# Query and key projections copied through a staging tile and two transfers in a decoder layer; forgetting values of four token tiles per bank

## The diff under test

A `qn` or `fqk` group is copied (and scaled) by one VectorE operation on 128 partitions into one of two staging tiles, and SyncE sends its upper and lower 64 rows to the two heads' tiles in two DMA transfers. The copy of group m waits for the two transfers of group m-2, and the first score tile of a unit waits for the transfers instead of the copies. `fv` comes in 4 groups per head pair instead of 16: four token tiles side by side in one bank, one copy. In the tail the banks are taken in the order in which the last two merge rounds release them, with a wait for each; the output projection waits for the merged tokens that it reads; `vn` has 6 tiles instead of 3; the load of `UP1` waits until all 16 transposes have landed; the load of the final gain stands behind the transposes. Context lines are cut, and hunks that only declare a semaphore, list the banks (`tail_banks = merge_banks(30) + merge_banks(31)`, that is 6, 7, 1, 2, 3, 4, 5, 0) or repeat a bank's index are left out.

```diff
@@ -390,8 +390,8 @@
         for tg in range(4):
...
                 G.append((('fqk', p, tg, w), [MM] * 8))
-        for i in range(16):
-            G.append((('fv', p, i), [0.057] * 8))
+        for i in range(4):
+            G.append((('fv', p, i), [0.057] * 32))
@@ -449,7 +449,7 @@
         c = costs.pop(0)
...
             f.groups.pop(0)
-            if kind[0] == 'fv' and kind[2] == 15:
+            if kind[0] == 'fv' and kind[2] == 3:
                 steps.append(('free', 'FOX%d' % kind[1]))
@@ -558,6 +558,9 @@
                 imp_add_no[a[0]] = len(imp_add_no) + 1
...
+
+    staged = [n for n, gr in enumerate(agroups) if gr['kind'][0] in ('qn', 'fqk')]
+    stage_no = {n: m for m, n in enumerate(staged)}
     holder = {}
@@ -695,6 +699,7 @@
         cbias2 = cv.alloc([2], F32)
...
         rstd = cv.alloc([16], F32)
+        staging = [RG[:, (cv.off - 64 - 1024) // 2:(cv.off - 64) // 2], identf[:, 0:256].bitcast(BF16)]
         topkV = topkVC[:, 0:256].rearrange('p (a b) -> p a b', a=8)
@@ -734,7 +739,8 @@
         vT = uT
...
         gmlp = cv3.alloc([1024], F32)
-        vn = [cv3.alloc([1024], BF16) for _ in range(3)]
+        NVN = 6
+        vn = [cv3.alloc([1024], BF16) for _ in range(NVN)]
         cv4 = Carver(32768 + 65536)
@@ -777,7 +784,7 @@
                 return valued, stage[6]
...
             if kind == 'FOX':
-                return filled, gat['fv', j, 15] + 1
+                return filled, gat['fv', j, 3] + 1
             if kind == 'MG':
@@ -787,6 +794,13 @@
             if kind == 'UP':
...
+
+        def final_step(kind):
+            return 31 if kind[0] == 'fv' else 7 if kind[0] in ('qn', 'fqk', 'mg') else 0
+
+        def landed(kind):
+            m = stage_no[gat[kind]]
+            return staged_in[m % 2], 32 * (m // 2 + 1)
@@ -868,13 +882,15 @@
                 if u['kind'] == 'fox':
                     w.wait_ge(aug_in[u['p']], 256)
-                    w.wait_ge(taken, max([gat['fqk', u['p'], t_, 1] for t_ in range(tg + 1)] + [gat['fqk', u['p'], tg, 0]]) + 1)
+                    for t_ in range(tg + 1):
+                        for s in range(2):
+                            w.wait_ge(*landed(('fqk', u['p'], t_, s)))
                     return
...
                     w.wait_ge(qxb_in, 64)
-                    w.wait_ge(taken, gat['qn', hl // 2, tg] + 1)
+                    w.wait_ge(*landed(('qn', hl // 2, tg)))
                 else:
@@ -891,7 +907,7 @@
...
                 if u['kind'] == 'fox':
-                    w.wait_ge(taken, gat['fv', u['p'], 4 * u['tg'] + 3] + 1)
+                    w.wait_ge(taken, gat['fv', u['p'], u['tg']] + 1)
                     if u['p'] == 1:
@@ -987,20 +1003,21 @@
                 if k == 0:
...
                 if kind[0] in ('qn', 'fqk', 'fv', 'mg'):
-                    cols = 512
+                    o, cols, kk = 0, 512, k
                     if kind[0] == 'qn':
...
                     elif kind[0] == 'fv':
-                        cols = 128
-                        lhsT, rhs = uT[:, k, token_rows(kind[2])], weights('FOX%d' % kind[1], 8)[:, k, 256:384]
+
+                        cols, kk, o = 128, k % 8, k // 8 * 128
+                        lhsT, rhs = uT[:, kk, token_rows(4 * kind[2] + k // 8)], weights('FOX%d' % kind[1], 8)[:, kk, 256:384]
                     else:
...
                         lhsT, rhs = weights('MG0', 8)[:, k, 256 * kind[1]:256 * kind[1] + 128], uT[:, k, 0:512]
-                    i = pe.matmul(out=banks[bank][:, 0:cols], lhsT=lhsT, rhs=rhs, start=k == 0, stop=k == 7)
-                    if k == 7:
+                    i = pe.matmul(out=banks[bank][:, o:o + cols], lhsT=lhsT, rhs=rhs, start=kk == 0, stop=kk == 7, skip_group_check=kind[0] == 'fv')
+                    if k == final_step(kind):
                         i.then_inc(merge_mm if kind[0] == 'mg' else filled, 1)
@@ -1074,10 +1091,14 @@
                 product(bD, 512, 4, lambda k: sbr[:, 4 + k, cb:cb + 128], lambda k: oT[:, 4 + k, token_group(tg)], merge_mm)
             for q, (kind, *a) in enumerate(tail):
-                bank = q % 8
+                bank = tail_banks[q % 8]
                 if q < 8:
-                    w.wait_ge(sig_set, 64)
-                    w.wait_ge(merged, 96)
+
+                    n, s = 30 + q // 4, q % 4
+                    if s < 2:
+                        w.wait_ge(sig_set, 2 * n + s + 1)
+                    else:
+                        w.wait_ge(merged, 3 * n + s - 1)
                 elif q - 8 in resid_no:
@@ -1086,6 +1107,7 @@
                     i, j = a
...
                     w.wait_ge(*loaded('OUT%d' % j))
+                    w.wait_ge(merged, 3 * (28 + i // 4) + 3)
                     product(bank, 512, 8, lambda k: yT[:, k, token_rows(i)], lambda k: so[:, k, :], tail_mm)
@@ -1190,7 +1212,7 @@
                     w.wait_ge(tail_mm, q + 1)
...
                     w.wait_ge(squared, 32)
-                    act.activation(out=sAB[a[2] % 2], in_=banks[q % 8][:, :], func=AF.Relu).then_inc(relu_set, 1)
+                    act.activation(out=sAB[a[2] % 2], in_=banks[tail_banks[q % 8]][:, :], func=AF.Relu).then_inc(relu_set, 1)
                 elif len(a[0]) == 2:
@@ -1340,12 +1362,15 @@
                     step.inc(dve.tensor_copy(out=a123[0], in_=cneg))
...
                     dve.tensor_tensor(out=r1, in0=cneg, in1=a123[0], op=ALU.subtract).then_inc(taken, 1)
-                elif kind[0] == 'qn':
-                    halves(bank, qnB[2 * kind[1]:2 * kind[1] + 2], kind[2], 0.125, 0, taken)
-                elif kind[0] == 'fqk':
-                    halves(bank, (FQ, FK)[kind[3]][kind[1]], kind[2], (0.125, 1.0)[kind[3]], 0, taken)
+                elif kind[0] in ('qn', 'fqk'):
+                    m = stage_no[n]
+                    w.wait_ge(staged_in[m % 2], 32 * (m // 2))
+                    if kind[0] == 'qn' or kind[3] == 0:
+                        dve.tensor_scalar(out=staging[m % 2], in0=banks[bank][:, :], scalar1=0.125, scalar2=None, op0=ALU.mult).then_inc(taken, 1)
+                    else:
+                        dve.tensor_copy(out=staging[m % 2], in_=banks[bank][:, :]).then_inc(taken, 1)
                 elif kind[0] == 'fv':
-                    dve.tensor_copy(out=FV[kind[1]][:, kind[2], :, 0:64], in_=banks[bank][:, 0:128].rearrange('p (g d) -> p g d', g=2)).then_inc(taken, 1)
+                    dve.tensor_copy(out=FV[kind[1]][:, 4 * kind[2]:4 * kind[2] + 4, :, 0:64], in_=banks[bank][:, :].rearrange('p (i g d) -> p i g d', i=4, g=2)).then_inc(taken, 1)
                 elif kind[0] == 'rows':
@@ -1369,7 +1394,7 @@
                     importance(units[a[0]])
...
                     top_step(*a)
-                elif kind == 'fill' and (a[1] == 7 or agroups[a[0]]['kind'][0] in ('sums', 'rows', 'ot')):
+                elif kind == 'fill' and a[1] == final_step(agroups[a[0]]['kind']):
                     fill_end(a[0])
@@ -1402,9 +1427,9 @@
             def v_scale(i):
...
                 w.wait_ge(rstd_set, i + 1)
-                if i >= 3:
-                    w.wait_ge(vt_in[i - 3], 16)
-                dve.scalar_tensor_tensor(out=vn[i % 3], in0=h[:, i, :], scalar=hst[3][:, i, 0:1], in1=gmlp, op0=ALU.mult, op1=ALU.mult).then_inc(vn_set, 1)
+                if i >= NVN:
+                    w.wait_ge(vt_in[i - NVN], 16)
+                dve.scalar_tensor_tensor(out=vn[i % NVN], in0=h[:, i, :], scalar=hst[3][:, i, 0:1], in1=gmlp, op0=ALU.mult, op1=ALU.mult).then_inc(vn_set, 1)
@@ -1452,6 +1477,9 @@
                 pos = STREAM.index(name)
...
                     w.wait_ge(*done_with(STREAM[pos - NSLOT]))
+                if name == 'UP1':
+
+                    w.wait_ge(vt_in[15], 16)
                 for n, (c0, c1) in enumerate(PIECES.get(name, [(0, 4096)])):
@@ -1553,6 +1581,13 @@
                     w.wait_ge(taken, a[0] + 1)
...
                         sp.dma_start(out=QN[g][hl][64:96, token_group(tg)], in_=QN[g][0][64:96, token_group(tg)]).then_inc(sel_in[g][tg - 2], 16)
+                elif kind == 'fill' and a[0] in stage_no and a[1] == 7:
+                    of = agroups[a[0]]['kind']
+                    m = stage_no[a[0]]
+                    to = qnB[2 * of[1]:2 * of[1] + 2] if of[0] == 'qn' else (FQ, FK)[of[3]][of[1]]
+                    w.wait_ge(taken, a[0] + 1)
+                    for a_ in range(2):
+                        sp.dma_start(out=to[a_][0:64, token_group(of[2])], in_=staging[m % 2][a_ * 64:(a_ + 1) * 64, :]).then_inc(staged_in[m % 2], 16)
                 elif kind == 'aug':
@@ -1577,10 +1612,9 @@
             sp.dma_start(out=gmlp, in_=gmlp_d).then_inc(gmlp_in, 16)
...
                 w.wait_ge(vn_set, i + 1)
-                sp.dma_start(out=vT[:, :, token_rows(i)], in_=vn[i % 3], transpose=True).then_inc(vt_in[i], 16)
-                if i == 13:
-                    w.wait_ge(tail_mm, 32)
-                    sp.dma_start(out=gfin, in_=gfin_d).then_inc(gfin_in, 16)
```

(7 more changed lines are left out.)

## What the kernel has to compute

```python
u = rms_norm(x, norm_mix)
q_n, kc, vc, ks, vs, kw, vw, gate_n, q_f, k_f, v_f, f_l = split(u @ w_in)
o_n = nsa_attention(q_n, ...)             # 8 heads of 64: compressed, selected and sliding-window branches, gated
csum = cumsum(log_sigmoid(f_l + bias))    # forgetting attention, 8 heads of 64
s = q_f @ k_f.T * 64 ** -0.5 + csum[t] - csum[s]
o_f = softmax(where(s_pos <= t_pos, s, -inf)) @ v_f
g_a, g_b = split(sigmoid(u @ w_merge_gate + b_merge_gate))
h = x + (g_a * (o_n @ w_branch_nsa) + g_b * (o_f @ w_branch_fox)) @ w_out
h = h + square(relu(rms_norm(h, norm_mlp) @ w_up)) @ w_down     # w_up 1024x4096
out = rms_norm(h, norm_final)
```

## Baseline

| | before |
|---|---|
| time, median of 3 executions | 1178.72 us (1177.71 to 1247.04) |
| profiled execution: its time | 1177.3 us |
| profiled execution: span of the slowest core | 1175.8 us (the eight cores: 1171.1 to 1175.8) |
| mean granted TensorE clock per core | 0.991 to 0.996 |
| PE busy in the span | 1121.5 us (95%) |
| DVE busy | 652.3 us (55%) |
| ACT busy | 612.1 us (52%) |
| POOL busy | 73.0 us (6%) |
| chain that ended last, by engine | PE 86%, DMA 6%, DVE 3%, issue 2%, ACT 2% |

### Profiler output for the unedited kernel

How to read it: one execution, slowest core, us unless ns; L and a number is a source line. 1 busy time by engine, 2 the same in 40 slices (tenths; PEclk the granted TensorE clock), 3 DMA queues, 4 the chain that set the end, 5 groups by cost and what they waited for, 6 DMA issues and landing times.

```text
span 1175.8 us, 25362 instructions; the slowest of 8 cores (1171.1 to 1175.8 us)
## 1 busy us (share of the span) xinstructions
PE 1121.5 (95%) x8607; PEld 605.4 (51%) x8607; DVE 652.3 (55%) x1482; ACT 612.1 (52%) x1248; POOL 73.0 (6%) x136
## 2 busy tenths in 40 slices
PE   2998999999999999999999999999999999999997
PEld 1555665676575757644444444444444444444443
DVE  1555767655545455633443476556556564747477
ACT  4755888899999999932222254321111212030354
POOL 1000222222110000000000000000000000000000
PEclk9998999999999999999999999999999999999999
DMA  9963000002011015172041165511111111111034
GB/s 195 205 155 58 5 10 10 6 7 43 11 17 27 3 21 100 29 248 75 1 72 36 41 113 92 115 36 37 37 37 36 36 37 37 37 36 36 1 123 164
DMA packets 36123, 70.04 MB, mean 60 GB/s; under 512 B 21312, under 2 KB 22080, under 8 KB 32032
## 3 DMA queue, kind: packets, MB, share of 16 engines
q0 software_dynamic: 5184, 34.15, 16.5%
q1 hardware_dynamic: 30816, 34.28, 10.1%
HBM read 89.38 MB, written 8.39 MB: 83 GB/s over the span
## 4 chain that ended last, share of the span: by engine, by line
PE 86%; DMA 6%; DVE 3%; issue 2%; ACT 2%; DVEq 0%; POOL 0%; SPq 0%; ACTq 0%; POOLq 0%
PE bank L808 55%; PE bank L959 13%; PE bank L1002 9%; PE bank L979 7%; DMA RG<-x 4%; DMA uT<-RG 1%; PE bank L962 1%; PE bank L1039 1%; ACT RG L1158 1%; DVE RG L1215 1%; DVE RG L1407 0%; ACT RG L1116 0%; DVE RG L1298 0%; PE bank L855 0%; ACT RG L1125 0%
## 5 line engine op out<-in xcount | busy, mean ns | idle before, releaser
L1158 ACT ACTIVATE RG<-bank 128x512 bf16<-128x512 f32 (+1 forms) x752 | 371.6, 629 | 27.3 <-PE bank L962 12.3
L808 PE MATMUL bank<-uT,arena 128*128 128x512 bf16 x1712 | 377.8, 379 | 1.2 <-ACT RG L1193 1.2
L808 PE MATMUL bank<-arena,RG 128*128 128x512 bf16 x1280 | 277.6, 379 | 1.8 <-DVE RG L1392 1.8
L808 PEld LDWEIGHTS bank<-uT,arena 128*128 128x128 bf16 x1712 | 167.2, 98 | 201.8 <-issue 2.1
L959 PE MATMUL bank<-RG 100*128 100x512 bf16 (+6 forms) x816 | 247.8, 339 | 3.0 <-DVE RG L1258 2.0
L1193 ACT ACTIVATE RG<-bank 128x512 f32<-128x512 f32 x128 | 76.3, 597 | 307.3 <-PE bank L808 292.8
L979 PEld LDWEIGHTS bank<-RG 128*128 128x128 bf16 x2864 | 171.3, 97 | 94.6 <-issue 13.5
L979 PE MATMUL bank<-RG 128*128 128x65 bf16 (+1 forms) x2864 | 209.4, 194 | 9.0 <-DVE RG L1363 4.9
L808 PEld LDWEIGHTS bank<-arena,RG 128*128 128x128 bf16 x1280 | 125.3, 98 | 153.0 <-issue 2.3
L1396 DVE TENSOR_TENSOR RG<-RG,bank 128x512 f32<-128x512 f32 x256 | 174.9, 686 | 49.0 <-PE bank L808 48.8
L1434 DVE TENSOR_TENSOR RG<-RG 128x512 bf16<-128x512 f32 x128 | 88.0, 692 | 123.4 <-ACT RG L1193 123.4
(11 more groups left out here) (114 smaller groups left out, 664.6 us busy)
## 6 DMA issues: line engine op xcount, KB each, us to landing
arena<-wall POOLq DMA_DIRECT2D x30, 1024.0 KB, 9.5
RG<-x SPq DMA_DIRECT2D x32, 512.0 KB, 14.2
out<-RG SPq DMA_DIRECT2D x32, 256.0 KB, 2.2
RG<-c_qx SPq DMA_DIRECT2D x8, 144.0 KB
arena<-wall POOLq DMA_DIRECT2D x4, 256.0 KB, 19.4
RG<-wall POOLq DMA_DIRECT2D x1, 1024.0 KB, 12.0
arena<-wall POOLq DMA_DIRECT2D x1, 576.0 KB, 11.2
RG<-c_kx SPq DMA_DIRECT2D x4, 144.0 KB
```

Of the source, the lines that this page charges most:

```text
L808: i = pe.matmul(out=banks[bank][:, 0:cols], lhsT=lhsT(k), rhs=rhs(k), start=k == 0, stop=k == n - 1)
L1158: act.activation(out=PT[t % NPT][:, 0:d['cols']], in_=banks[t % 4][:, 0:d['cols']], func=AF.Exp).then_inc(exped, 1)
```

## Timing with the edit

Faster: a run takes 0.77% less time than it did.

The changed kernel takes 1169.5 us in the median (before, measured beside it: 1177.89 us). The ratio is 0.9923, 95% interval 0.9911 to 0.9936, so about 9 us less; 1173.4 us was forecast, in a range of 1165 to 1181. The profiled execution took 1167.03 us, its slowest core spans 1165.5 us, and the eight cores lie between 1158.8 and 1165.5 us.

A forecast was written before the change was run, and what follows sets the result against it. ScalarE's exponentials, with TensorE almost as full, were taken to bound the kernel to about 500 us, then TensorE alone; 1178.7 - 2.5 (attention) - 1.8 (handover) - 1.0 (up-projection) = 1173.4 us, between 1165 and 1181.

The forecast's parts named there:

- the first term: Attention: a shorter VectorE queue removes less than half of TensorE's waits of 3.9 and 2.9 us for VectorE, about 2.5 us.
- ScalarE's exponentials set the pace: From 160 to about 500 us, ScalarE's exponentials bound the kernel, busy 175.84 of 190 us, with TensorE almost as full.
- Nearly all of it is slack: Of VectorE time saved in attention, some 27 us on staged groups and 7 us on value copies, nearly none shortens the kernel.
- The handover from merge to output projection: Tail: the bank order and per-bank waits remove this handover, 1.8 us.
- The wait before the first up-projection: Six normalized tiles and the held UP1 load remove most of 1.2 us there, counted as 1.0 us.
- The way to the other side: Attention: late staging transfers stall VectorE half a microsecond on 30 of 40 groups, costing 10 us; slower by over 2%: 0.03.
- the four value tiles per bank: Value copies: four of 291 ns become one of about 0.69 us, saving VectorE another 7 us, nearly all slack.

## Afterwards

### Why the prediction was right, and which term was too small

The main cause of the gain: VectorE copies a 128x512 bank in 689 ns, as long as a bank's half (687 ns), so 40 query and key groups cost it half as much, and waits that TensorE had behind these copies go: its waits for VectorE during attention fall from 12.5 to 5.6 us in the mean of the cores. With the two half copies put back alone the kernel took 1174.85 us instead of 1169.5 (before: 1177.89); with the one staging copy done twice, 1178.91 us.

- **Direction, mechanism and time.** Forecast were 1173.4 us, 5.3 us less than before, by a shorter VectorE queue in attention and two shorter handovers in the tail. Measured were 1169.5 us, ratio 0.9923 (0.9911 to 0.9936), about 9 us less: the same causes, and more of it. That this still lies in the range of 1165 to 1181 us is in part luck: the first term was three times too small, and a loss that was not foreseen (last point) hid part of it. Without that loss the kernel took 1164.22 us.
- **The term that was too small: attention.** The prediction said that the shorter queue "should remove less than half of" TensorE's 6.8 us of waits for VectorE, "about 2.5 us". The stage became 8.1 us shorter in the mean of the cores (397.5 to 389.4) and 5.3 us on the core that was slowest in both traces. Two things made the estimate low. It took two rows of waits from 150 us on, 6.8 of the 12.5 us that TensorE waited for VectorE in the stage, which starts at 108 us: from 105 to 205 us alone the value products waited 7.5 us. And not half but nearly three quarters of that went, to 2.0 us. Up to the 200th exponential alone the stage gained 6.6 us, and TensorE's idle time there fell from 8.7 to 2.9 us.
- **"ScalarE's exponentials set the pace."** The rows do not show this: TensorE was busier than ScalarE in both stretches that the prediction names (182.32 against 175.84 of 190 us, 128.89 against 127.35 of 130), and what went was idle time of TensorE.
- **"Nearly all of it is slack."** This held for three quarters: of some 34 us of VectorE time that were forecast to go, 32 did (652.3 to 620.2 us), and 8 us reached the stage, where 2.5 were expected. A low mean load (113 of 190 us from 160 to 350 us) did not mean that no copy stood in the way; it is the queue at a few places that counts.
- **The handover from merge to output projection, 1.8 us.** Right: 5.4 to 3.6 us from the last sigmoid to the first residual.
- **The wait before the first up-projection, 1.0 us.** Right in size, wrong in place: the MLP's stretch went from 382.5 to 381.3 us, but the wait stood before the 11th up-projection. Transposes that were held up beside two weight loads (16.6 us instead of about 3) kept VectorE waiting 10.1 us for a normalized tile, its squares held up a ReLU, and TensorE waited for that ReLU's bank. With the old tail put back alone the kernel took 1171.23 us, so the tail brings about 2.5 us of the gain.
- **The way to the other side: transfers that land late hold up VectorE (about 1184 us).** Not in this kernel, where no staging copy waited more than 0.9 us for anything but TensorE, but by a margin of one group. When the values came one token tile at a time, the last staging copies fell into three weight loads, one waited 8.26 us for transfers that land in 2.0 us in the median, TensorE stood still for 2 to 5 us, and the kernel took 1172.85 us. With those loads held as well, it took 1167.44 us. So the four value tiles per bank, credited with VectorE time in the prediction, help here by moving work away from a collision; apart from that their gain is too small for these times to show.
- **What the prediction did not see: part was given back.** A later weight load (MG2) opened a gap of up to 3.2 us on TensorE near 460 us; a packet of instructions that landed late beside the load is the likely link. On three cores 3.4 us at 1.2 instead of 2.4 GHz followed, and these three are the slowest. With that load held, the kernel took 1164.22 us, ratio 0.9888 (0.9873 to 0.9904).

### What to carry to other kernels

Judge a queue that is in order not by its mean load but by the waits that stand behind it, and read them over the whole stage: here VectorE, busy 67 of 97 us, cost TensorE more than 7 us in that stretch. When work on a critical stage gets denser, look again at what the bulk loads now run beside: holding weight loads back was worth 4 to 5 us in two runs (by the ratios), about half of what the change brought. A staging buffer that is emptied by DMA costs nothing only as long as no copy needs a buffer whose transfers started inside a load that fills the DMA engines.

### What the runs showed of the hardware that was not expected

- TensorE stood still for 0.8 to 3.2 us without a wait of the program while a weight load was in flight, and did not when the load was held. It went on 1.5 to 1.9 us after a 16 KB packet of the instruction queue had landed, on every core, and this packet came 3 to 6 us earlier with the load held, measured from the packet before it. The Trainium skill ("Advanced Engine Details and Errata", section "ISA Cache") says that an engine's instructions sit in a cache with lines of 16 KB. The instruction queue's 74 packets of 1.21 MB, 16 KB each, agree with that line size; what a late line costs it does not say, and the gap is the only measure here.
- A transfer of 64 KB within SBUF landed in 2.0 us in the median of the profile, but two that were issued among three weight loads, at 426.9 and 427.4 us, landed only at 436.8 and 441.3 us. The Trainium skill ("DMA: Bandwidth & Descriptors", section "Anatomy of one DMA — SWDGE (gpsimd) path") gives, for transfers that GpSimd starts, about 2.0 us as the part that does not grow with the size. SyncE's transfers here agree in the median; beside full DMA engines the measured 10 to 14 us decide.
- After the gap of 2.1 to 5.1 us in the kernel with one value tile per bank, TensorE's granted clock fell from 2.4 to 1.2 GHz for 6.8 us on six of the eight cores, so that the gap cost more than its length: the gaps are 3.5 us long in the mean, and the stretch from the 600th to the 660th exponential took 35.6 us against 30.4 us with the three loads held.
